# Layer 1 of the mixture of experts: 96 slots per expert instead of 64, and no spare block that is always computed

## The chip, the cores and the metric

One core of a Trainium2 chip runs the whole program. The metric is the time of one execution on the device, in microseconds (us). The span of a profile runs from the first to the last instruction that the profiler recorded.

## What is computed

The reference is a two-block network on 256 tokens of width 1024 (with 256 context tokens in the first block). The part that matters here is the mixture of experts at the end of each of the two layers of the first block. Layer 0 routes 512 tokens (latent and context), layer 1 only the 256 latent ones. Each token goes to 8 of 64 experts, and one shared expert is added for all:

```python
def moe_ffn(h, w_router, e_bias, w_gate, w_up, w_down, s_gate, s_up, s_down):
    scores = jax.nn.sigmoid((h @ w_router).astype(jnp.float32))
    _, idx = lax.top_k(scores + e_bias, TOP_K)              # 8 of 64
    wts = jnp.take_along_axis(scores, idx, axis=-1)
    wts = wts / wts.sum(-1, keepdims=True) * ROUTE_SCALE
    ...
    def expert_block(args):                                  # for each expert, on its tokens
        a = jax.nn.silu(xb @ w_gate[e]) * (xb @ w_up[e])     # 1024 -> 256
        return a @ w_down[e]                                 # 256 -> 1024
    ...
    return routed + shared
```

All of it is float32. One expert has 2048 KB of gate and up weights and 1024 KB of down weights.

## The kernel before, in words

Nobody knows before the run how many tokens an expert gets. So the kernel gives every expert a fixed number of slots, `CAPS[layer]`: 96 in layer 0, 64 in layer 1. Tokens beyond that go to spare blocks of 64 slots, each of which belongs to one expert that overflowed. Four spare blocks (`ALWAYS_SPARE`) are always computed, in both layers, whether they are needed or not; any further ones are computed by a loop at the end of the stage (`general`, with the `body` functions of each engine), which runs only as often as the router's count `n_rest` says.

The order of a layer, in `expert_layer` (L2031):

1. `router_stage` (L934): scores, top 8, the rank of every token within its expert, and from it the row of its result. The vector engine (DVE) does this as a chain of small operations, each of which waits for the one before. L1009 and L1010 are run only where the cap is over 64: they send the tokens of ranks 64 to 95 to the rows of the third part. The rows end in `result_rows` (L1017).
2. `experts_stage` (L1092). GpSimd (POOL) writes the token numbers into a table in device memory, one indirect transfer for 128 of them (L1229); the table is read back, turned, and used to gather the tokens' rows, 128 slots (a "unit") at a time (L1237). Beside that, the tensor engine (PE) computes the shared expert (L1263, L1273).
3. Then the routed experts, as a list of jobs. A "full" job (L1290, L1311) is the first 64 slots of a pair of experts. With 96 slots there is also a "third" job for each pair (L1297, L1319): slots 64 to 95 of both experts, in tiles of 32 columns; four third parts, from two pairs, share a unit. A "spare" job is 64 slots of one expert, by the same lines in tiles of 64 columns. So layer 0 has 32 full, 32 third and 4 spare jobs on 50 units; layer 1 has 32 full and 4 spare jobs on 34 units.
4. `combine_stage` (L1543) gathers the eight results of each token and adds them up.

The order on PE for each job j, written out by hand: turn the gathered rows of a later unit (`turn_for`, L1281), turn the gated activations of job j (`turn_gates`, L1303), gate and up product of job j+1, down product of job j. ScalarE (ACT) copies the turned rows, computes silu, copies half of the down product and issues the stores of results (L1441, one of 512 KB for a full job; L1421, four of 64 KB for a third job, two of 128 KB for a spare one). DVE multiplies silu and up (L1501), copies the turned gated values (L1510) and the other results (L1518, L1523).

The weights come through a ring (`ExpertRing`, L1049) with six places for gate and up weights and four for down weights. SyncE (SP) issues the loads in the order in which places come free: a place is free when the last job that uses the expert has read it, which is the third job where there is one. For a spare block, SP reads the expert's number from a register first (L1194).

At the end of the stage DVE waits until the last small stores have landed (L1526), and the combine stage starts when all engines have met.

Of the kernel before, what the change touches and what calls it, by code (L numbers as in the profile page):

```python
# [21 lines left out]
P = 128  # L22
# [12 lines left out]
N_EXPERTS = 64  # L35
TOP_K = 8
ROUTE_SCALE = 2.5
SPARE = 64
ALWAYS_SPARE = 4
CAPS = (96, 64)  # L40
GRID_W = 64
GRID_ROWS = LAT // GRID_W
NA_HEADS = 8
# [16 lines left out]
class Chain:  # L60


    def __init__(self, eng, sem):
        self.eng, self.sem, self.count = eng, sem, 0
# [35 lines left out]
def copy_on(nc, engine, out, in_):  # L100

    if engine == "v":
        return nc.vector.tensor_copy(out, in_)
    return nc.scalar.activation(out, in_, ACT.Copy)
# [45 lines left out]
def chunk_list(weights):  # L150
    return [weights[c] for c in range(weights.shape[0])]
# [229 lines left out]
def transpose_stage(nc, name, psum, ident, n_groups, pieces, source, drain):  # L381

    with Stage(nc, name) as st:
        transposed, v_drained, s_drained = st.sem("transposed"), st.sem("v_drained"), st.sem("s_drained")
        block = st.block()

        @block.tensor
        def _(pe):
            for j in range(n_groups):
                if j >= NBANKS:  # L390

                    pe.wait_ge(s_drained if j % 2 else v_drained, (j - NBANKS) // 2 + 1)
                for i in range(pieces):
                    src = source(j, i)
                    m, n = src.shape
                    last = nc.tensor.transpose(psum[0:n, j % NBANKS, i * m:(i + 1) * m], src, ident[0:m, 0:m])
                last.then_inc(transposed, 1)

        @block.vector
        def _(dve):  # L400
            for j in range(0, n_groups, 2):
                dve.wait_ge(transposed, j + 1)
                drain("v", j, psum[:, j % NBANKS, :]).then_inc(v_drained, 1)

        @block.scalar
        def _(act):
            for j in range(1, n_groups, 2):
                act.wait_ge(transposed, j + 1)
                drain("s", j, psum[:, j % NBANKS, :]).then_inc(s_drained, 1)
# [478 lines left out]
def spare_blocks(tokens, cap):  # L888

    of_one = -(-(tokens - cap) // SPARE)  # L890
    fewest = (cap + (of_one - 1) * SPARE + 1) / of_one
    return 2 * math.ceil(tokens * TOP_K / fewest / 2)


class Routing:


    def __init__(self, st, tok_tiles, cap):
        self.tok_tiles, self.cap, self.pairs = tok_tiles, cap, N_EXPERTS // 2
        self.main_units = N_EXPERTS * cap // P  # L900
        self.spare, self.thresholds = spare_blocks(tok_tiles * P, cap), -(-(tok_tiles * P - cap) // SPARE)
        shape = [P, tok_tiles, N_EXPERTS]
        self.weight, self.row = st.sbuf("weight", shape), st.sbuf("row", shape)
        self.top = st.sbuf("top", [P, tok_tiles, TOP_K])
        self.result_rows = st.sbuf("result_rows", [P, tok_tiles, TOP_K], mybir.dt.uint32)
        self.share = st.sbuf("share", [P, tok_tiles, TOP_K])
        self.upto = st.sbuf("upto", [P, N_EXPERTS])
        self.spare_expert = st.sbuf("spare_expert", [P, self.spare], mybir.dt.uint32)
        self.n_rest = st.sbuf("n_rest", [P, 1], mybir.dt.uint32)
# [182 lines left out]
def experts_stage(nc, name, psum, ident, ring, cols, inputs, routing, h_dram, who_dram, results, acc):  # L1092
# [5 lines left out]
    tok_tiles, spare, pairs, main_units = routing.tok_tiles, routing.spare, routing.pairs, routing.main_units  # L1098
    tokens = tok_tiles * P
    thirds = routing.cap > SPARE  # L1100
    few = ALWAYS_SPARE
    nd = tok_tiles * 2


# [903 lines left out]
def first_block(nc, i, psum, ident, x, acc, mod_cols, mod_dram, h_dram, who_dram, results):  # L2008
# [8 lines left out]
    def norm_vectors(st, layer, which, starts=True):  # L2017

        gain, shift = (i["ln1_g"], i["ln1_b"]) if which == 0 else (i["ln2_g"], i["ln2_b"])
        gates = [gate(layer, 2 + 3 * which, row) for row in range(2 if layer == 0 else 1)]  # L2020
        return Vectors(nc, st, f"ln{which + 1}_{layer}_vec", [gain[layer], shift[layer]] + gates, starts)
# [9 lines left out]
    def expert_layer(layer, tok_tiles):  # L2031

        with Stage(nc, f"moe{layer}") as st:
            cols = st.sbuf("cols", [P, KD, TOK])
            routing = Routing(st, tok_tiles, CAPS[layer])
            with Stage(nc, f"experts_ahead{layer}") as st2:
                inputs = RouterInputs(nc, st2, i["w_router"][layer], i["moe_bias"][layer], i, layer, who_dram[layer])
                ring = ExpertRing(nc, st2, i["experts"], layer * (N_EXPERTS + 1))
                transpose_stage(nc, f"h2_cols{layer}", psum, ident, KD, tok_tiles, lambda j, t: acc[:, t, j * P:(j + 1) * P],
                                lambda engine, j, bank: copy_on(nc, engine, cols[:, j, 0:tok_tiles * P], bank[:, 0:tok_tiles * P]))  # L2040
                router_stage(nc, f"router{layer}", psum, cols, inputs, routing)
                experts_stage(nc, f"experts{layer}", psum, ident, ring, cols, inputs, routing, h_dram[0:tok_tiles * P, :], who_dram[layer], results, acc)
            combine_stage(nc, f"combine{layer}", acc, routing, results)


    with Stage(nc, "ln1_ahead0") as outer:
        vectors = norm_vectors(outer, 0, 0, starts=False)
        with Stage(nc, "ab_ahead") as ahead:
            cols = [ahead.sbuf(k, [P, KD, TOK], F32R) for k in ("cols_hi", "cols_lo")]
            stream = WeightStream(nc, ahead, "ab_in", chunk_list(i["ab_w_in"]), depth=2)  # L2050
            modulated_cols(nc, "h0", psum, ident, x, cols, mod_cols, 0, 1)
            with Stage(nc, "ab") as st:
                proj = st.sbuf("proj", [P, 4, 3 * BANK])
                split_rows_product(nc, "ab_in", psum, cols, stream, 4, proj)
                out_stream = WeightStream(nc, st, "ab_out", chunk_list(i["ab_w_out"]))
                vectors.start()
                norm_rope_stage(nc, proj, i["qk_gains"], i["rope"])
                with Stage(nc, "ab_qk") as st2:
                    qk = st2.sbuf("qk", [P, 8, TOK])
                    transpose_stage(nc, "qk_t", psum, ident, 8, 4, lambda j, t: proj[:, t, LAT + j * HEAD:LAT + (j + 1) * HEAD],  # L2060
                                    lambda engine, j, bank: copy_on(nc, engine, qk[:, j, :], bank))
                    units = [(h, t) for t in range(4) for h in range(6)]
                    first_key = lambda u: 0 if u[1] < 2 else LAT
                    attention_stage(
                        nc, "ab_att", psum, ident, units,
                        lambda u: [(0, qk[:, u[0], u[1] * P:(u[1] + 1) * P], qk[:, 6 + u[0] // 3, first_key(u):TOK])],
                        lambda u: TOK - first_key(u), lambda u: [], HEAD ** -0.5,
                        lambda u: [proj[:, t, 10 * HEAD + (u[0] // 3) * HEAD:10 * HEAD + (u[0] // 3 + 1) * HEAD] for t in range(first_key(u) // P, 4)],
                        lambda u: acc[:, u[1], u[0] * HEAD:(u[0] + 1) * HEAD], HEAD,
                        idle_fill=results[(N_EXPERTS * CAPS[0] // P + ALWAYS_SPARE // 2) * P:, :])  # L2070
                fourier_stages(nc, psum, proj, cols, i["ab_w_fnet"], i["dft_tokens"], i["dft_channels"])
                split_transpose_stage(nc, "ab_o", psum, ident, 6, 4, lambda j, t: acc[:, t, j * HEAD:(j + 1) * HEAD],
                                      lambda j: cols[0][:, 2 + j, :], lambda j: cols[1][:, 2 + j, :])
                split_rows_product(nc, "ab_out", psum, cols, out_stream, 4, acc)
        experts_input(0, 4, vectors)
    expert_layer(0, 4)


# [583 lines left out]
def program(nc, i, out):  # L2662
    with Stage(nc, "all") as st:
        psum = st.stack.enter_context(nc.psum_tensor("psum", [P, NBANKS, BANK], F32))
        mod_dram = nc.dram_tensor("mod_dram", [DEPTH, 2, 6 * D], F32, kind="Internal").ap()
        h_dram = nc.dram_tensor("h_dram", [TOK, D], F32, kind="Internal").ap()
        results = nc.dram_tensor("results", [N_EXPERTS * CAPS[0] + spare_blocks(TOK, CAPS[0]) * SPARE, D], F32, kind="Internal").ap()
        who_dram = [nc.dram_tensor(f"who_dram{layer}", [P, P], F32, kind="Internal").ap() for layer in range(DEPTH)]
# [47 lines left out]
def shape_tables():  # L2716
# [24 lines left out]
    steps = []  # L2741
    for cap in CAPS:
        first = e * SPARE if cap == SPARE else e // 4 * (4 * cap) + e % 4 * SPARE
# [92 lines left out]
```

## Time and profile before

| | us |
|---|---|
| median of 3 runs | 3682.45 (3678.59 to 3685.77) |
| the profiled execution, its own time | 3681.22 |
| its span | 3679.4 |
| PE busy, share of the span | 2807.9, 76% |
| DVE busy | 1232.2, 33% |
| ACT busy | 807.3, 22% |
| bytes moved | 839.06 MB, mean 228 GB/s |

PE is busy for 76% of the span, but this is an average over stages with different limits. The page's slices show two long stretches in which the DMA engines are busy for 90% or more: about 550 to 1150 us, the experts of layer 0, and about 1600 to 2150 us, the experts of layer 1. In the first PE is also at 90% or more, in the second at 70 to 80%. What a group of instructions waited for stands in the view of waits; an idle time put down to "issue" is one for which the profile shows no releasing instruction.

### The profile page before, as it was taken

How to read it: one execution, taken by the hardware profiler on the slowest of the kernel's cores; microseconds unless marked ns; L12 is line 12 of the kernel's file. 1: busy time of each engine (PE TensorE's matmuls, PEld its weight loads, DVE VectorE, ACT ScalarE, POOL GpSimd, SP SyncE). 2: the span in 40 equal slices, each digit the busy share in tenths (PEclk: the TensorE clock that was granted, in tenths of full speed). 3: DMA queues.
4: the chain of work that ended last, by engine and by line, in shares of the span. 5: the costliest groups of instructions: out<-in, count | busy, mean ns of one | idle time of the engine just before them, and what ended most of it. 6: DMA issues, size and time to landing. Idle time of an engine off the chain costs nothing. (4 is left out here: it accounts for less than half of the span.)

```text
span 3679.4 us, 44183 instructions
## 1 busy us (share of the span) xinstructions
PE 2807.9 (76%) x17836; PEld 1902.8 (52%) x17836; DVE 1232.2 (33%) x1866; ACT 807.3 (22%) x1126; POOL 247.3 (7%) x211
## 2 busy tenths in 40 slices
PE   4557468999996078478878743998648989989799
PEld 3445333344443076242323223985535979987598
DVE  0234441111112634320000024434853445444353
ACT  0114111111110022111111103420122443333343
POOL 0000231000002300020000010000000000000000
PEclk8879789999998589789998976999869999997699
DMA  9614148999997621189999973523022535431342
GB/s 387 257 77 168 40 196 321 421 423 422 421 418 289 205 99 63 67 300 428 427 428 427 427 266 146 205 103 139 25 114 117 206 126 206 159 139 54 130 179 97
DMA packets 125222, 839.06 MB, mean 228 GB/s; under 512 B 33496, under 2 KB 35672, under 8 KB 70904
## 3 DMA queue, kind: packets, MB, share of 16 engines
q1 hardware_dynamic: 87864, 742.20, 49.9%
q0 software_dynamic: 20544, 50.39, 3.7%
q10 hardware_dynamic: 16640, 44.05, 3.1%
q8 instruction: 122, 2.00, 0.2%
q14 instruction: 52, 0.43, 0.0%
HBM read 792.39 MB, written 63.17 MB: 233 GB/s over the span
## 5 line engine op out<-in xcount | busy, mean ns | idle before, releaser
L1290 PE MATMUL psum<-experts_ahead_ring_up,moe_cols 128*64 128x512 f32 x2048 | 457.4, 599 | 0.0
L1834 PE MATMUL psum<-second_x_hi,ffn_up_hi 128*128 128x256 f32 x1408 | 402.2, 286 | 46.1 <-DVE ffn_up_lo L1909 46.1
L1834 PE MATMUL psum<-second_x_lo,ffn_up_hi 128*128 128x256 f32 x1408 | 401.5, 285 | 0.0
L1834 PE MATMUL psum<-second_x_hi,ffn_up_lo 128*128 128x256 f32 x1408 | 401.4, 285 | 0.0
L1311 PE MATMUL psum<-experts_ahead_ring_down,experts_gated_t 128*64 128x512 f32 x1024 | 275.1, 686 | 104.4 <-issue 104.4
L1834 PEld LDWEIGHTS psum<-second_x_hi,ffn_up_hi 128*128 128x128 f32 x1408 | 273.6, 194 | 48.7 <-DVE ffn_up_lo L1909 47.3
L1290 PEld LDWEIGHTS psum<-experts_ahead_ring_up,moe_cols 128*64 128x64 f32 x2048 | 142.4, 138 | 268.9 <-issue 267.0
L1834 PEld LDWEIGHTS psum<-second_x_lo,ffn_up_hi 128*128 128x128 f32 x1408 | 273.6, 194 | 1.4
L1834 PEld LDWEIGHTS psum<-second_x_hi,ffn_up_lo 128*128 128x128 f32 x1408 | 273.4, 194 | 0.0
L1501 DVE TENSOR_TENSOR experts_gated<-experts_silu,psum 128x256 f32<-128x256 f32 (+1 forms) x104 | 38.5, 370 | 618.6 <-ACT experts_silu L1415 618.6
L1909 DVE TENSOR_TENSOR ffn_up_lo<-second_ring_up,ffn_up_hi 128x4096 fp32r<-128x4096 f32 x44 | 194.4, 4425 | 121.8 <-ACT ffn_up_hi L1871 121.8
L1311 PEld LDWEIGHTS psum<-experts_ahead_ring_down,experts_gated_t 128*64 128x64 f32 x1024 | 85.5, 155 | 276.9 <-issue 276.9
L1871 ACT ACTIVATE ffn_up_hi<-second_ring_up 128x4096 fp32r<-128x4096 f32 x44 | 158.5, 3611 | 5.3 <-PEq L87 5.3
L1518 DVE COPY experts_y<-psum 128x512 f32<-128x512 f32 x64 | 44.2, 691 | 330.4 <-PE psum L1311 330.4
L1237 POOL DMA_INDIRECT experts_x_rows<-h_dram,experts_who x84 | 83.2, 990 | 992.9 <-PE psum L1281 968.8
L1297 PE MATMUL psum<-experts_ahead_ring_up,moe_cols 128*32 128x256 f32 (+1 forms) x2304 | 146.5, 381 | 0.0
L1846 PE MATMUL psum<-ffn_down_hi,ffn_gated_hi 128*128 128x512 f32 x352 | 137.4, 390 | 0.0
L1846 PE MATMUL psum<-ffn_down_hi,ffn_gated_lo 128*128 128x512 f32 x352 | 137.4, 390 | 0.0
L1846 PE MATMUL psum<-ffn_down_lo,ffn_gated_hi 128*128 128x512 f32 x352 | 136.9, 389 | 0.0
L1415 ACT ACTIVATE experts_silu<-psum 128x256 f32<-128x256 f32 (+1 forms) x104 | 35.6, 342 | 460.5 <-PE psum L1290 395.2
L1398 ACT ACTIVATE moe_cols<-psum 128x512 f32<-128x512 f32 x168 | 91.2, 595 | 198.5 <-issue 135.8
L1281 PEld LDWEIGHTS psum<-all_ident,experts_x_rows 128*128 128x128 f32 x672 | 74.8, 145 | 87.9 <-issue 70.3
(410 smaller groups left out, 4354.9 us busy)
## 6 DMA issues: line engine op xcount, KB each, us to landing
experts_ahead_ring_up<-in_experts SPq DMA_DIRECT2D x138, 2048.0 KB, 22.7
experts_ahead_ring_down<-in_experts SPq DMA_DIRECT2D x138, 1024.0 KB, 17.8
second_ring_up<-in_ffn SPq DMA_DIRECT2D x44, 2048.0 KB, 9.2
mod_w<-in_w_mod SPq DMA_DIRECT2D x24, 2048.0 KB, 22.6
second_ring_down<-in_ffn SPq DMA_DIRECT2D x44, 1024.0 KB, 5.0
results<-experts_y ACTq DMA_DIRECT2D x64, 512.0 KB, 10.6
second_ring_up<-in_attn_w_qkv SPq DMA_DIRECT2D x9, 2048.0 KB, 7.7
results<-ab_att_zeros SPq DMA_DIRECT2D x28, 512.0 KB, 5.6
```

The costliest lines, as they stand in the source:

```text
L1237: nc.gpsimd.indirect_dma_start(out=x_rows[:, q % 2, :], out_offset=None, in_=h_dram, in_offset=bass.IndirectOffsetOnAxis(ap=who[:, u:u + 1 ...
L1281: last = nc.tensor.transpose(psum[:, TURN + k // 4, (k % 4) * P:(k % 4 + 1) * P], x_rows[:, slot, k * P:(k + 1) * P], ident[:])
L1290: last = nc.tensor.matmul(psum[64 * e:64 * e + 64, bank, :], x[:, k, 64 * e:64 * e + 64], w[:, k, :, :].rearrange("p a n -> p (a n)"), sta ...
L1297: last = nc.tensor.matmul(psum[at:at + size, bank, 0:256].rearrange("p (a n) -> p a n", a=2), x[:, k, who_at:who_at + size], w[:, k, :, h ...
L1311: last = nc.tensor.matmul(psum[64 * e:64 * e + 64, DOWN + half, :], gated_t[:, m, 64 * e:64 * e + 64], ring.down_rows(item)[:, m, half * B ...
L1398: nc.scalar.activation(cols[:, 4 * half:4 * half + 4, slot * P:(slot + 1) * P], psum[:, TURN + half, :].rearrange("p (k n) -> p k n", n=P) ...
L1501: v.tensor_tensor(gated[:, 0:width], silu[:, 0:width], psum[:, UP + j % 2, width:2 * width], ALU.mult).then_inc(gates, 1)
L1518: v.tensor_copy(y[:, f % 2, BANK:D], psum[:, DOWN + 1, :]).then_inc(y_high, 1)
L1834: last = nc.tensor.matmul(psum[:, 2 * m + kind, 0:LAT], w[:, j, k, at], h[:, k, :], start=k == 0 and which == 0, stop=k == KD - 1 and whic ...
L1846: last = nc.tensor.matmul(psum[:, 4 + 2 * t + half, :], g[:, j, m, t * P:(t + 1) * P], w[:, j, m, half * BANK:(half + 1) * BANK], start=kn ...
L1871: nc.scalar.activation(up_hi[:, j, :, :].rearrange("p k n -> p (k n)"), raw_up[:, j, :], ACT.Copy).then_inc(up_his, 1)
L1909: nc.vector.tensor_tensor(up_lo[:, j, :, :].rearrange("p k n -> p (k n)"), raw_up[:, j, :], up_hi[:, j, :, :].rearrange("p k n -> p (k n)" ...
```

## The change

`CAPS` becomes (96, 96) and `ALWAYS_SPARE` becomes a pair, (4, 0), so that layer 0 stays as it is. In layer 1 there are then 32 full and 32 third jobs, no spare job, and 48 units. The loop for further spare blocks stays; its blocks are now numbered from 0 in layer 1.

```diff
-ALWAYS_SPARE = 4
-CAPS = (96, 64)
+ALWAYS_SPARE = (4, 0)
+CAPS = (96, 96)
...
-    def __init__(self, st, tok_tiles, cap):
-        self.tok_tiles, self.cap, self.pairs = tok_tiles, cap, N_EXPERTS // 2
+    def __init__(self, st, tok_tiles, cap, always_spare):
+        self.tok_tiles, self.cap, self.pairs, self.always_spare = tok_tiles, cap, N_EXPERTS // 2, always_spare
...
-    few = ALWAYS_SPARE
+    few = routing.always_spare
...
-            routing = Routing(st, tok_tiles, CAPS[layer])
+            routing = Routing(st, tok_tiles, CAPS[layer], ALWAYS_SPARE[layer])
...
-                        idle_fill=results[(N_EXPERTS * CAPS[0] // P + ALWAYS_SPARE // 2) * P:, :])
+                        idle_fill=results[(N_EXPERTS * CAPS[0] // P + ALWAYS_SPARE[0] // 2) * P:, :])
```

## Rows read from the trace of the kernel before

**Rows 1.** Table by stretch, layer 1: start:end, length, busy per engine, clock, DMA share, GB/s.
```profile
1900.00:2000.00 100.00, 78.55 (x348) 28.89 (x346) 9.22 (x18) 12.39 (x24) 5.93 (x6) 0.91 1.01 428
```

**Rows 2.** Waits of PE in layer 1 (1590 to 2215): total us, times, longest us.
```profile
PE psum L1311 <- issue: 104.4, 30, 8.0
```

**Rows 3.** Timeline of PE in layer 1: start us, us, instruction, idle before it.
```profile
1622.07 9.04 PE L1290 MATMUL psum<-experts_ahead_ring_up,moe_cols 128*64 128x512 f32 x32
...
1632.42 7.09 PE L1290 MATMUL psum<-experts_ahead_ring_up,moe_cols 128*64 128x512 f32 x32
...
1644.12 7.09 PE L1290 MATMUL psum<-experts_ahead_ring_up,moe_cols 128*64 128x512 f32 x32
...
1680.40 5.35 PE L1311 MATMUL psum<-experts_ahead_ring_down,experts_gated_t 128*64 128x512 f32 x16 [4.89 <-issue]
...
2171.06 0.33 PE L1303 MATMUL psum<-all_ident,experts_gated 128*128 128x128 f32 x1
```

**Rows 4.** Table by stretch, layer 0, columns as in rows 1.
```profile
960.00:1060.00 100.00, 100.00 (x768) 39.88 (x767) 14.73 (x32) 15.57 (x32) 7.91 (x8) 1.00 1.02 423
```

**Rows 5.** Waits of PE in layer 0 (560 to 1180), all that it lists.
```profile
PE psum L1281 <- DMA experts_x_rows<-h_dram,experts_who: 8.4, 1, 8.4
PE psum L1281 <- ACT moe_cols L1398: 1.3, 1, 1.3
PE psum L1319 <- DVE experts_gated_t L1510: 0.8, 1, 0.8
```

**Rows 6.** Timeline of PE in layer 0: first job, two pairs, last third, last spares.
```profile
567.64 8.90 PE L1290 MATMUL psum<-experts_ahead_ring_up,moe_cols 128*64 128x512 f32 x32
...
603.71 7.09 PE L1290 MATMUL psum<-experts_ahead_ring_up,moe_cols 128*64 128x512 f32 x32
...
639.68 7.09 PE L1290 MATMUL psum<-experts_ahead_ring_up,moe_cols 128*64 128x512 f32 x32
...
1142.17 0.33 PE L1303 MATMUL psum<-all_ident,experts_gated 128*128 128x128 f32 x1
...
1159.93 0.33 PE L1303 MATMUL psum<-all_ident,experts_gated 128*128 128x128 f32 x1
...
1165.51 0.33 PE L1303 MATMUL psum<-all_ident,experts_gated 128*128 128x128 f32 x1
```

**Rows 7.** Layer 1, 1590 to 2180: gathers' queue (packets, MB); issues (count, KB, landing us).
```profile
q0 software_dynamic: 5334, 8.41, 3.9%
...
experts_ahead_ring_down<-in_experts SPq DMA_DIRECT2D x65, 1024.0 KB, 27.0
...
results<-experts_y_small ACTq DMA_DIRECT2D x8, 128.0 KB, 2.4
experts_x_rows<-h_dram,experts_who POOLq DMA_INDIRECT x34, 10.7
```

**Rows 8.** Layer 0, 560 to 1180, the same columns.
```profile
q0 software_dynamic: 7400, 17.54, 7.4%
...
experts_ahead_ring_down<-in_experts SPq DMA_DIRECT2D x64, 1024.0 KB, 13.0
...
results<-experts_y_small ACTq DMA_DIRECT2D x128, 64.0 KB, 6.8
```

**Rows 9.** Timeline of DVE in layer 1's router.
```profile
1576.91 0.29 DVE L1011 SCALAR_TENSOR_TENSOR router_step<-router_rank,router_base 128x128 f32<-128x128 f32 x1
1577.23 0.29 DVE L1012 TENSOR_TENSOR moe_row<-moe_row,router_step 128x128 f32<-128x128 f32 x1
```

**Rows 10.** Timeline: first gather of each layer's combine; store issues of a spare and a third.
```profile
2182.66 0.96 POOL L1559 DMA_INDIRECT combine_rows<-results,moe_result_rows  x1 [27.96 <-PEq L84]
...
1175.56 0.96 POOL L1559 DMA_INDIRECT combine_rows<-results,moe_result_rows  x1 [26.41 <-PEq L84]
...
2166.32 1.12 ACTq L1421 DMA_DIRECT2D results<-experts_y_small  x2
...
613.44 1.82 ACTq L1421 DMA_DIRECT2D results<-experts_y_small  x4
```

## The prediction, made before the change was run

> **What bounds the kernel now.** The change touches one stage, the experts of layer 1, so I read that stage and took the average over the span for nothing. The page's slices show it as the second long stretch with the DMA engines at 90% or more. The table by stretch gives its steady part [rows 1]: 428 GB/s, DMA share 1.01, PE busy 78.55 of 100 us at a mean granted clock of 0.91. The view of waits says what PE lacks: 104.4 us in 30 waits ahead of the down product, with no releasing instruction [rows 2]. The down product waits for the weight ring, for the values of DVE and for free banks; the engines that do the two last are idle for most of the stage, so it is the ring. The timeline shows one such wait, and behind it the same 16 matmuls take 5.35 us: after an idle time the granted clock is down at 1.2 GHz [rows 3]. So this stage is bound by weight traffic.
>
> Next I looked for a place where the new work already runs: layer 0 has the same 32 pairs with 96 slots. There PE is busy for 100 of 100 us at clock 1.00 [rows 4], and the waits list no ring at all, only three short waits at the stage's start and end [rows 5]. That stage is bound by PE, although its DMA share is 1.02 too: its ring is full, so transfers start when PE frees a place. Layer 0 is a measured model of what layer 1 becomes.
>
> **What the change removes.** Four spare jobs: 4 x (2048 + 1024) KB = 12.58 MB of weights, 29.4 us at 428 GB/s, and eight stores of 128 KB, 1.05 MB [rows 7]. On PE a spare job is 1165.51 - 1159.93 = 5.58 us [rows 6], 22.3 us for four. The two units that fed them go, and SP's register reads of the spare experts' numbers with their wait on the shares. None of these is on the way of a later step once the jobs are gone. The router's table of spare experts shrinks from 32 to 28 entries; that is DVE work beside the listing of the tokens, and I cost it at nothing.
>
> **What it adds.** 32 third jobs, 16 units with them (gather on POOL, eight turns on PE, two copies on ACT), and 128 stores of 64 KB. POOL, ACT and DVE do the same in layer 0 without holding PE up [rows 5]; ACT's four store issues are 1.82 us a job [rows 10] in a period of 18 us, beside PE. Their instructions wait on nothing new, except that ring places are now freed by the third job instead of the full one, so SP's next load waits longer. That also holds in layer 0, where the next weights still come in time.
>
> On PE it is dear. Without waits and at full clock, a pair in layer 1 takes 1644.12 - 1632.42 = 11.70 us [rows 3]. In layer 0 two pairs take 639.68 - 603.71 = 35.97 us, 17.99 for one [rows 6]. So 6.3 us a pair come in, 201 us for 32 pairs. Against it stand what leaves: 104.4 us of waits, 22.3 us of spare jobs, and what the low clock costs. The last I do not estimate, since the whole stage can be taken from layer 0.
>
> DMA must keep up with 17.99 us a pair. Two experts are 6.29 MB; stores are 1.5 units of 512 KB, 0.79 MB; the gathers move the same 8.41 MB as before [rows 7], 0.26 MB a pair, as empty slots are not fetched. Sum 7.34 MB, 17.2 us at 428 GB/s, or 408 GB/s at PE's pace. Layer 0 carries 17.54 MB by its gathers' queue [rows 8], most of it these gathers, so 0.2 to 0.3 MB more a pair, in the same 17.99 us, at 423 GB/s [rows 4], and its down weights land in 13.0 us [rows 8] against 27.0 here [rows 7]. So the ring is covered, by a margin of 4 to 5%.
>
> **The sum.** (a) From the first routed product to the turn of the last job's gates: layer 0, up to its last third job, 1142.17 - 567.64 = 574.53 us [rows 6]; the first product is 9.04 us in layer 1 against 8.90 [rows 3, 6], so 574.67. Layer 1 has now 2171.06 - 1622.07 = 548.99 [rows 3]. Difference +25.7 us. (b) The router runs L1009 and L1010 in layer 1 as well, in the chain that ends in the result rows, and everything up to the first gather waits for that. The two neighbours of the same shape start 0.32 us apart [rows 9], so +0.64; bounds 0 (the stage's end hides it) and 0.9. (c) The tail from the last turn of gates to the first gather of the combine: now 2182.66 - 2171.06 = 11.60 us [rows 3, 10], in layer 0 10.05 [rows 6, 10], both with a spare job last. A third job issues four stores in 1.82 us where a spare issues two in 1.12 [rows 10], so the last leaves 0.70 us later: 12.30. Bounds: 10.05 plus nothing, and 11.60 plus two such steps; that is -1.6 to +1.4. I take +0.7, as the row of this very stage is the nearest. What follows, combine and norm, reads as many rows as before.
>
> Sum: 25.7 + 0.64 + 0.7 = +27.0 us on the profiled execution's 3681.22 us, 3708.3. That execution lies 1.2 us under the median of the runs shown, so for the median 3682.45 + 27.0 = 3709.5 us, +0.73%.
>
> **The rivals.**
>
> *The stage stays bound by DMA* (faster). Then bytes decide: 12.58 MB of weights and 1.05 MB of spare stores go (with the full jobs' stores unchanged), and 32 third jobs store 8.39 MB: net -5.24 MB, -12.2 us at 428 GB/s, with (b) and (c) -10.9 us, 3671.5. It decides from the point at which a pair's 7.34 MB take longer than PE's work on a pair. For it: the DMA share reads 1.01 in both layers. Against it: PE's work, 17.99 us, is that of a stage whose waits list no ring at all [rows 5, 6], and 7.34 MB need 17.2 us. A page bears on it: the Trainium skill, "DMA: Bandwidth & Descriptors", section Specifications, gives one core about 358 GB/s from HBM. By that a pair's 7.34 MB would take 20.5 us (an estimate from that page), DMA would bind before and after, and the change would gain 14.6 us. The trace disagrees with it: this stage moves 428 GB/s over 100 us [rows 1]. So the chance is 4%.
>
> *Waits come back beside the thirds* (slower than forecast). 64 KB stores are in the way of weights, and some ring waits stay: at 400 GB/s a pair takes 18.35 us, +0.36 x 32 = +11.5, 3721. Against it, layer 0 has the same 128 stores [rows 8]. 3%.
>
> *The loop for further spare blocks runs.* Without computed spares, one expert over 96 tokens starts it. A round is serial: a gather (10.7 us to landing [rows 7]), two loads of 3.15 MB (7.3 us each at 428 GB/s), two jobs of 5.6 us, some stores: 40 us or more, so 3750. Routing the reference's own inputs gives 90, 87, 74 and 66 tokens for layer 1's four largest experts and at most 63 for all others: four blocks are needed before, none after. The trace agrees that nothing beyond four ran: 34 gathers are 32 units and two spare ones [rows 7]. 2%.
>
> *No change that can be measured.* The thirds' work fits largely into the 104.4 us of waits and the low clock. The working above has counted both in full, since layer 0's period has neither; it would need a period of 17.2 us. 2%.
>
> **How the numbers follow.** Forecast 89%, rivals 4, 3, 2 and 2%. The range takes the bounds of (b) and (c), about -2.3 to +1 us, 2 us for (a), and 3.5 us for the spread of the runs (3678.59 to 3685.77): 3703 to 3716, somewhat drawn out on the upper side towards the second rival, 3702 to 3717. 0.2%, 7.4 us, is about what a measurement of this kernel can tell from no change: slower by more 94%, same 2%, faster 4%.
>
> **What would show it.** Right: in layer 1 PE is busy for 100 of 100 us at clock 1.00, two pairs take 35.97 us, the ring waits ahead of L1311 are gone (under 5 us), the rate falls to about 408 GB/s, first product to last turn of gates is 574.7 us, and 134 loads of each kind stand where 138 stood. Wrong: waits ahead of L1311 of tens of us (DMA still binds), a period under 17.9 us, an instruction on L1248 (the loop runs), or a time gained or lost outside 1570 to 2215 us.

## The result, and the profile after

The changed kernel takes 3702.77 us (median of 5 runs, 3698.14 to 3708.49) against 3683.64 us for the kernel before in the same set: ratio 1.0052, 95% interval 1.0037 to 1.0066, that is +19.1 us (+13.6 to +24.3). It is slower, by seven tenths of the forecast +27.0 us; the forecast time, 3709.5, was 6.7 us too high, and 3702.77 lies 0.8 us inside the low edge of the range. The profiled execution took 3702.77 us, its span is 3700.9 us (3679.4 before).

Layer 1 in the table by stretch (start:end, length, busy per engine with counts, granted clock, DMA share, GB/s), to be read beside [rows 1]:

```profile
1800.00:1900.00 100.00, 100.00 (x777) 39.90 (x779) 15.18 (x34) 15.32 (x32) 7.94 (x8) 1.00 1.01 409
1900.00:2000.00 100.00, 100.00 (x813) 40.75 (x814) 15.45 (x34) 16.95 (x35) 8.93 (x9) 1.00 1.01 407
```

PE went from 78.55 to 100 of 100 us and the granted clock from 0.91 to 1.00, while the rate fell from 428 to 407 GB/s. It is the picture of layer 0 [rows 4], at a rate some 15 GB/s lower. The DMA share did not move, 1.01: it stays full while fewer bytes move, so here it does not tell which of the two is the bound.

The waits of PE in the stage (1560 to 2230):

```profile
PE psum L1281 <- DMA experts_x_rows<-h_dram,experts_who: 8.2, 1, 8.2
...
PE psum L1281 <- ACT moe_cols L1398: 1.3, 1, 1.3
...
PE psum L1319 <- DVE experts_gated_t L1510: 0.9, 1, 0.9
```

The 104.4 us ahead of L1311 [rows 2] are gone. Of the gathers and the routed jobs three waits stay, those of layer 0 [rows 5]; the lines left out belong to the router, the shared expert and the turn of the token numbers, which come earlier.

PE's timeline, for the terms of the sum [rows 3, 6]:

```profile
1621.29 7.99 PE L1290 MATMUL psum<-experts_ahead_ring_up,moe_cols 128*64 128x512 f32 x32
...
1656.45 7.09 PE L1290 MATMUL psum<-experts_ahead_ring_up,moe_cols 128*64 128x512 f32 x32
...
1692.42 7.09 PE L1290 MATMUL psum<-experts_ahead_ring_up,moe_cols 128*64 128x512 f32 x32
...
2177.62 7.09 PE L1290 MATMUL psum<-experts_ahead_ring_up,moe_cols 128*64 128x512 f32 x32
2184.64 1.92 PE L1319 MATMUL psum<-experts_ahead_ring_down,experts_gated_t 128*32 128x512 f32 x16
2186.49 0.44 PE L1303 MATMUL psum<-all_ident,experts_gated 128*128 128x128 f32 x2
...
2194.04 0.33 PE L1303 MATMUL psum<-all_ident,experts_gated 128*128 128x128 f32 x1
```

Two pairs take 1692.42 - 1656.45 = 35.97 us, to the hundredth what layer 0 takes. From the first routed product to the last turn of gates, which is called the stage from here on, it is 2194.04 - 1621.29 = 572.75 us against 548.99 before: +23.8 us.

The DMA issues of layer 1 (1590 to 2200; count, KB, us to landing), for [rows 7]:

```profile
q0 software_dynamic: 7311, 8.42, 4.0%
...
experts_ahead_ring_down<-in_experts SPq DMA_DIRECT2D x61, 1024.0 KB, 9.5
...
results<-experts_y_small ACTq DMA_DIRECT2D x128, 64.0 KB, 6.5
experts_x_rows<-h_dram,experts_who POOLq DMA_INDIRECT x48, 9.8
```

The gathers move the same 8.4 MB in 48 instead of 34 transfers, so empty slots are not fetched, and down weights land in 9.5 us where they took 27.0. The router now has its two operations more, in the chain, for [rows 9] (timeline of DVE):

```profile
1574.15 0.29 DVE L1007 TENSOR_TENSOR moe_row<-router_rank,experts_ahead_row_steps 128x128 f32<-128x128 f32 x1
1574.47 0.29 DVE L1009 SCALAR_TENSOR_TENSOR router_step<-router_rank,experts_ahead_row_steps 128x128 f32<-128x128 f32 x1
1574.80 0.29 DVE L1010 TENSOR_TENSOR moe_row<-moe_row,router_step 128x128 f32<-128x128 f32 x1
...
1576.62 0.17 DVE L1017 TENSOR_SCALAR moe_result_rows<-moe_top 128x16 uint32<-128x16 f32 x1
```

And the first gather of the combine, for [rows 10]:

```profile
2205.76 0.96 POOL L1559 DMA_INDIRECT combine_rows<-results,moe_result_rows  x1 [35.56 <-PEq L84]
```

### The profile page after: what moved, and what is told of

The parts are those of the page before. It is cut to its first block and busy times, and to the rows that moved or that the text cites. A ratio compares the mean times of both kernels' runs of the same rounds, so it can differ in the third digit from the quotient of the medians.

```text
span 3700.9 us, 49804 instructions
## 1 busy us (share of the span) xinstructions
PE 2937.7 (79%) x20376; PEld 1965.4 (53%) x20376; DVE 1267.0 (34%) x1952; ACT 830.6 (22%) x1182; POOL 259.1 (7%) x225
## 5 line engine op out<-in xcount | busy, mean ns | idle before, releaser
L1501 DVE TENSOR_TENSOR experts_gated<-experts_silu,psum 128x128 f32<-128x128 f32 (+1 forms) x132 | 46.5, 353 | 713.7 <-ACT experts_silu L1415 713.7
L1297 PE MATMUL psum<-experts_ahead_ring_up,moe_cols 128*32 128x256 f32 (+1 forms) x4224 | 249.0, 381 | 0.0
L1311 PE MATMUL psum<-experts_ahead_ring_down,experts_gated_t 128*64 128x512 f32 x1024 | 233.8, 598 | 0.0
L1297 PEld LDWEIGHTS psum<-experts_ahead_ring_up,moe_cols 128*32 128x32 f32 (+1 forms) x4224 | 135.2, 111 | 92.4 <-issue 10.9
L1398 ACT ACTIVATE moe_cols<-psum 128x512 f32<-128x512 f32 x196 | 106.4, 594 | 324.5 <-issue 269.3
L1237 POOL DMA_INDIRECT experts_x_rows<-h_dram,experts_who x98 | 97.3, 993 | 1026.8 <-PE psum L1281 1000.4
L1415 ACT ACTIVATE experts_silu<-psum 128x128 f32<-128x128 f32 (+1 forms) x132 | 43.5, 329 | 483.8 <-PE psum L1290 402.9
L1311 PEld LDWEIGHTS psum<-experts_ahead_ring_down,experts_gated_t 128*64 128x64 f32 x1024 | 67.8, 136 | 136.0 <-issue 136.0
L1281 PEld LDWEIGHTS psum<-all_ident,experts_x_rows 128*128 128x128 f32 x784 | 86.9, 144 | 98.4 <-issue 81.2
```

The costliest lines, as they stand in the source:

```text
L1237: nc.gpsimd.indirect_dma_start(out=x_rows[:, q % 2, :], out_offset=None, in_=h_dram, in_offset=bass.IndirectOffsetOnAxis(ap=who[:, u:u + 1 ...
L1281: last = nc.tensor.transpose(psum[:, TURN + k // 4, (k % 4) * P:(k % 4 + 1) * P], x_rows[:, slot, k * P:(k + 1) * P], ident[:])
L1297: last = nc.tensor.matmul(psum[at:at + size, bank, 0:256].rearrange("p (a n) -> p a n", a=2), x[:, k, who_at:who_at + size], w[:, k, :, h ...
L1311: last = nc.tensor.matmul(psum[64 * e:64 * e + 64, DOWN + half, :], gated_t[:, m, 64 * e:64 * e + 64], ring.down_rows(item)[:, m, half * B ...
L1398: nc.scalar.activation(cols[:, 4 * half:4 * half + 4, slot * P:(slot + 1) * P], psum[:, TURN + half, :].rearrange("p (k n) -> p k n", n=P) ...
L1415: nc.scalar.activation(silu[:, 0:width], psum[:, UP + j % 2, 0:width], ACT.Silu).then_inc(silus, 1)
```

## The experiments

All times are against the kernel before on the same chip. The length of the stage, read from each kernel's own timeline of PE as above, is the sharper number, since the time of a run also moves outside of it; each length comes from one profile.

| kernel | stage, us | median, us | before, us | ratio (95% interval) |
|---|---|---|---|---|
| before | 548.99 | | 3683.64 | |
| the change | 572.75 | 3702.77 | 3683.64 | 1.0052 (1.0037 to 1.0066) |
| the change again | 572.35 | 3703.65 | 3679.96 | 1.0066 (1.0053 to 1.0079) |
| 96 slots, spares back | 598.07 | 3726.21 | 3679.96 | 1.0130 (1.0116 to 1.0145) |
| the change, half loads | 573.16 | 3700.45 | 3679.96 | 1.0059 (1.0046 to 1.0072) |
| before, half loads | 401.68 | 3531.92 | 3679.12 | 0.9602 (0.9586 to 0.9618) |
| thirds 7 of 8 | 558.88 | 3691.35 | 3679.96 | 1.0033 (1.0021 to 1.0046) |
| thirds 6 of 8 | 548.25 | 3679.40 | 3679.12 | 0.9999 (0.9990 to 1.0009) |
| thirds 4 of 8 | 547.02 | 3676.48 | 3679.12 | 0.9990 (0.9981 to 1.0000) |
| 64 slots, no spares | 507.60 | 3640.04 | 3679.12 | 0.9899 (0.9882 to 0.9915) |
| 64 slots, spares early | 539.63 | 3670.17 | 3680.00 | 0.9976 (0.9960 to 0.9991) |
| 64 slots, spares by the loop | (506.29, without them) | 3735.90 | 3680.00 | 1.0155 (1.0140 to 1.0171) |

**The change again.** No edit.

> The changed kernel, unchanged, timed again beside the kernel before. The first five runs gave +19.1 us (interval of the ratio 1.0037 to 1.0066, so +13.6 to +24.3); the forecast was +27.0. Theory A (the stage costs what PE's work says, and the difference to the forecast lies outside the stage, in parts that both kernels share): the stage from the first routed product to the last turn of gates is again 572.7 us within 1.5 us, and the time before and after the stage moves from run to run by some us; ratio 1.005 to 1.007. Rival B (the forecast of +27 was right and the first runs were low): ratio over 1.007.

+24.3 us by the ratio. The stage is the same within 0.4 us, as theory A has it. The changed kernel's two medians lie 0.9 us apart; it is the kernel before that moved, from 3683.64 to 3679.96 us, and in the two later sets below it is at 3679.12 and 3680.00. So +19.1 is more likely low than +24.3 high. The two intervals overlap from 1.0053 to 1.0066, +19 to +24 us: the forecast of +27.0 is too high by the first set and within the second's interval (+19.5 to +29.1).

**Is PE the bound with 96 slots, and were weights the bound with 64?** The same edit in both kernels takes weight traffic away and leaves every instruction of PE in place:

```diff
     def load_up(self, sp, item, place):
         j = item % self.up_depth
-        sp.dma_start(self.up[:, j, :], self.weights[place][:, 0:4 * D]).then_inc(self.up_loaded[j], 16)
+        n = 2 * D if self.first > 0 and item >= self.up_depth else 4 * D
+        sp.dma_start(self.up[:, j, 0:n], self.weights[place][:, 0:n]).then_inc(self.up_loaded[j], 16)
```

> The changed kernel, but in layer 1 only half of each expert's gate and up columns is loaded from the seventh item on (the other half of the place keeps old weights, so the layer's output is left wrong): 1.05 MB less per expert, 2.1 of 7.34 MB per pair, all instructions of PE as they are. Theory (PE is the bound): no change against the changed kernel, -3 to +1 us, stage 572.7 us, rate about 292 GB/s. Rival (the stage is still bound by weight traffic, the PE rows only look full): 29% less to move, -100 us or more.

> The kernel before, but in layer 1 only half of each expert's gate and up columns is loaded from the seventh item on (the layer's output is left wrong); all instructions of PE as they are. Theory (with 64 slots the stage is bound by weight traffic): 2.1 of 7.1 MB per pair fall away, 11.6 us a pair at 428 GB/s, which is what PE needs (11.70 us); the waits of 104.4 us and the low clock go with them, -125 to -145 us against the kernel before, stage 549 to about 405 to 425 us. Rival (the waits ahead of the down product come from the copies of ScalarE and VectorE or from the order of the queues): near 0.

In the changed kernel the stage stays at 573.16 us, with the traffic down to 283 to 302 GB/s (292 expected) and room in the DMA share; one stretch of its table:

```profile
1800.00:1900.00 100.00, 100.00 (x811) 40.53 (x811) 15.30 (x33) 15.25 (x32) 7.91 (x8) 1.00 0.77 283
```

In the kernel before it goes from 549.0 to 401.7 us, -147 us, a little more than the -125 to -145 expected. Its waits and its table:

```profile
PE psum L1312 <- issue: 3.9, 1, 3.9
```
```profile
1800.00:1900.00 100.00, 100.00 (x496) 37.67 (x496) 12.73 (x25) 17.64 (x34) 8.89 (x9) 1.00 1.01 422
```

The waits ahead of the down product go from 104.4 to 3.9 us (the line is one further down in this kernel) and the clock is back at 1.00. So weights were the bound with 64 slots, and are not with 96. This is the step on which the forecast stands, and it holds.

**How far is PE the bound?** The gate and up product of a third job is cut in its depth, with all transfers as they are (n is 7, 6 and 4):

```diff
-                for k in range(KD):
+                depth = n if kind == "third" and tok_tiles == 2 else KD
+                for k in range(depth):
...
-                                                 w[:, k, :, h * P:(h + 1) * P], start=k == 0, stop=k == KD - 1)
+                                                 w[:, k, :, h * P:(h + 1) * P], start=k == 0, stop=k == depth - 1)
```

> The changed kernel, but the gate and up product of a third job in layer 1 sums over seven of the eight parts of the width (one eighth of that product is left out): 8 of 64 matmuls, 0.45 us a job less on PE, transfers as they are. Theory (PE is the bound): -14.3 us against the changed kernel, one to one; about +5 us against the kernel before. Rival (DMA sets the pace): 0, with ring waits that take up the 14 us.

> The changed kernel, but the gate and up product of a third job in layer 1 sums over six of the eight parts of the width (a quarter of that product is left out): 0.90 us a job less on PE. With seven of eight the stage went from 572.6 to 558.9 us. Theory (PE is the bound until DMA is met at about 537 us of stage, from the 12.2 us of bytes that the change takes out of the 549.0 us): again one to one, stage 545 us, -27 us against the changed kernel. Rival (DMA is met at 17.2 us a pair, a stage of 550 us): no more than -23 us, with the first ring waits.

> The same with four of eight parts (half of that product is left out): 1.80 us a job less on PE, 57 us in all. Theory (DMA takes over): the stage stops at DMA's floor, 537 us (rival floor 550), -36 us (rival -23) against the changed kernel and not -57; DMA rate back at about 428 GB/s, ring waits of some 15 to 35 us. This is the forecast's rival, the change as it would be if DMA were the bound: about -11 us against the kernel before. If nothing but PE mattered: -57 us.

With seven of eight parts the stage is 13.7 us shorter than the mean of the two runs of the change (572.55), one to one with the 14.3 us taken off PE, and no ring wait appears. With six it is 24.3 shorter, not 28.7, and the first ring waits are there:

```profile
PE psum L1312 <- issue: 2.7, 3, 1.3
```

With four it is 25.5 shorter, where PE has 57 less to do. Waits and a stretch of this one:

```profile
PE psum L1312 <- issue: 23.1, 19, 2.6
```
```profile
1800.00:1900.00 100.00, 93.41 (x647) 36.97 (x643) 15.67 (x35) 16.07 (x35) 8.89 (x9) 1.00 1.02 425
```

At 425 GB/s weights bind again, at a stage of 547 to 548 us. I had expected 537 from the bytes that the change removes; 550, from 17.2 us a pair, was the better number. So the margin by which PE is the bound is 25 us of 573, 4.4%, and the change as it would be with weights as the bound gives 0.9990, hardly a gain that this measurement can tell from none. The margin is that of a whole stage, which starts with full ring places: in the last run PE keeps its own pace, 16.3 us a pair, for nine pairs, and the 22 pairs behind them (1764.85 to 2151.90 us) take 17.6 us each, with their waits and what the clock loses in them, against 17.99 in the changed kernel. In a longer stage the margin would be 2 to 4%, an estimate from this period and from 7.34 MB at 425 GB/s, 17.3 us.

**The two halves of the change.** One kernel has 96 slots and puts the spare jobs back (`ALWAYS_SPARE = (4, 4)`). The other keeps 64 slots and drops the spare jobs, and also the loop:

```diff
-CAPS = (96, 96)
+CAPS = (96, 64)
...
+            if tok_tiles == 2:
+                return
             used = eng.value_load(routing.n_rest[0:1, 0:1], min_val=0, max_val=(spare - few) // 2)
```

> 96 slots in layer 1, but the four always computed spare blocks are put back: one half of the change alone. Theory (PE is the bound with 96 slots): four spare jobs of 5.58 us and about two more turns of 0.93 us lengthen the stage by 22 to 25 us against the changed kernel, so +41 to +50 us against the kernel before, with no waits ahead of the down products, as DMA has the slack of the whole stage to load 12.58 MB. Rival (DMA is the bound with 96 slots too): 12.58 MB at 408 GB/s, +31 us or more against the changed kernel, with ring waits at the end.

> The other half of the change alone: layer 1 keeps 64 slots, and its four spare jobs and the loop behind them are left out (61 tokens of overflow are not computed). Theory (this stage is bound by weight traffic): 12.58 MB less at 428 GB/s, -29 us; or, as the last three spare jobs run when all weights are there, at PE's 5.6 us each, -22 us at least. Rival (the spares were covered by other waits): -10 us or less.

With 96 slots, four spare jobs cost 598.07 - 572.55 = 25.5 us, near what PE needs for them (22.3 us and two turns of 0.93; its first product also took 9.10 us, 1.1 to 1.5 more than in the change), and no ring wait appears. With 64 slots, to drop them gives 41.4 us of stage and 39.1 us of time, more than the 29 us of their weights that I had expected. Taken in this order the +23.8 us of the change are -41.4 us for the spares and 572.75 - 507.60 = +65.2 us for the thirds. What the spares are worth hangs on the other half: 25.5 us beside thirds, 41.4 without.

**Why the spares cost more than their bytes.** At the end of the kernel before, and of the one without spares, PE's timeline reads:

```profile
2148.09 5.43 PE L1311 MATMUL psum<-experts_ahead_ring_down,experts_gated_t 128*64 128x512 f32 x16 [8.01 <-issue]
...
2171.06 0.33 PE L1303 MATMUL psum<-all_ident,experts_gated 128*128 128x128 f32 x1
```
```profile
1622.48 9.05 PE L1292 MATMUL psum<-experts_ahead_ring_up,moe_cols 128*64 128x512 f32 x32
...
2130.08 0.44 PE L1305 MATMUL psum<-all_ident,experts_gated 128*128 128x128 f32 x2
2131.43 3.65 PE L1313 MATMUL psum<-experts_ahead_ring_down,experts_gated_t 128*64 128x512 f32 x16 [0.91 <-DVE experts_gated_t L1512]
```

The last pair's down product starts 2148.09 - 1622.07 = 526.0 us after the first product before, and 2131.43 - 1622.48 = 509.0 us without spares: 17 us later, with a ring wait of 8.01 us. Behind it the spare jobs run one after the other for 23 us. So I moved the four jobs, in the kernel before, from behind the 32nd pair to behind the 16th:

```diff
-        jobs = [("full", p) for p in range(pairs)]
+        cut = 16
+        jobs = [("full", p) for p in range(cut)]
...
     jobs += [("spare", s) for s in range(few)]
+    if not thirds:
+        for p in range(cut, pairs):
+            unit_order.append(p)
+            first_job.append(len(jobs))
+            last_job.append(len(jobs))
+            jobs.append(("full", p))
...
```

> The kernel before (64 slots, four spare jobs in layer 1), but layer 1 runs the four spare jobs after the 16th pair instead of after the 32nd; items, ring places and loads are renumbered to that order. Nothing is left out. Leaving the spares out took 41.4 us off the stage, though their bytes are worth only 31.8 us (13.6 MB at 428 GB/s). Theory (at the end of the list they also cost a serial stretch: their gate and up loads are queued ahead of the last pair's down weights, and four jobs of 5.6 us then run when DMA has little left): in the middle they cost their bytes alone, stage 507.6 + 31.8 = about 539 us, -10 us against the kernel before, ratio about 0.997. Rival (the position does not matter, 41 us is what four more jobs cost a stage bound by weights): 549 us, no change.

```profile
1620.62 7.97 PE L1309 MATMUL psum<-experts_ahead_ring_up,moe_cols 128*64 128x512 f32 x32
...
2160.25 0.44 PE L1322 MATMUL psum<-all_ident,experts_gated 128*128 128x128 f32 x2
```

The stage is 2160.25 - 1620.62 = 539.6 us, as expected, and the time 0.9976 (0.9960 to 0.9991) of the kernel before, -8.8 us (the interval reaches from -15 to -3). In the middle the four jobs cost 32.0 us against the kernel without them, which is their bytes; at the end they cost 41.4. This version, with nothing left out, is faster than both kernels, by a quarter of a per cent than the one before. That a job costs less in the middle is shown; how the 17 us ahead of the last pair's down product come about, by the order of the loads as expected above, is argued from the order and the one wait.

**The loop for further spare blocks.** Only `CAPS = (96, 64)` in the changed kernel, so that four blocks go through the loop in two rounds:

> 64 slots in layer 1 and no spare job that is always computed, so the loop for further spare blocks runs, two rounds of two blocks. Nothing is left out. Leaving the blocks out altogether gave -39 us against the kernel before. Theory (a round is serial: gather, two loads of 3.15 MB each after the other's use, two jobs, stores): 40 us or more a round, so at least +41 us against the kernel before, and slower than the changed kernel. Rival (the rounds are cheap, since no other work competes): 15 us a round, -10 us.

+55.9 us against the kernel before; against the kernel without spares some 95 us for two rounds, 47 to 48 us each. The waits of PE show half of it:

```profile
PE psum L1281 <- DMA experts_x_rows<-h_dram,experts_who_now: 25.2, 2, 13.9
PE psum L1297 <- DMA experts_ahead_ring_down<-in_experts: 21.4, 2, 10.8
```

Each round waits for its gather and for the second block's weights, which are loaded only when the first block's down product is done.

## Why the prediction was right, point by point

**The bound before: right.** The half loads took 147 us off this stage; the ring it was, not the copies.

**Layer 0 as the model: right.** The period of two pairs came out as 35.97 us, the clock at 1.00, the rate at 407 to 409 GB/s for 408, the loads of each kind at 134, and no instruction of the loop's body appears. "The ring is covered, by a margin of 4 to 5%" is what the cut thirds measured, 4.4%, over the whole stage. The price behind it, 17.2 us a pair, was a little low: once weights bound, a pair took 17.6.

**Term (a), +25.7 us: measured +23.8.** Two pieces were missed. Layer 0's stretch up to its last third has one turn of rows that belongs to its spare units:

```profile
1124.88 7.09 PE L1290 MATMUL psum<-experts_ahead_ring_up,moe_cols 128*64 128x512 f32 x32
...
1133.76 1.09 PE L1281 MATMUL psum<-all_ident,experts_x_rows 128*128 128x128 f32 x8
```

In layer 1 the second-last turn of gates follows the thirds' down product at once (2184.64, 2186.49 above). From the last full job's gate and up product to the last turn it is 1142.17 - 1124.88 = 17.29 us there [rows 6] and 2194.04 - 2177.62 = 16.42 here, 0.87 us less. And the first product took 7.99 us and not 9.04, as the granted clock rose earlier in it (mean over its first 9 us 0.89, before 0.78); in the second run of the change 7.59 (0.94). 0.87 + 1.05 = 1.92 us is the whole difference to 574.67. Only the first piece belongs to the change. The second is chance: over the twelve profiles the first product takes 7.6 to 9.1 us, with 64 slots as with 96.

**Term (b), +0.64 us: right in its own place, not settled beyond it.** From L1007 to L1017 the router takes 1576.62 - 1574.15 = 2.47 us, 1.83 before (1578.41 - 1576.58). From there to the first product it is 44.67 us against 43.66 before, but over the profiles with full loads this way takes 42.3 to 44.7 us with 96 slots and 43.3 to 45.2 with 64. Whether the 0.64 us arrive can't be told.

**Term (c), +0.7 us: measured +0.1.** 2205.76 - 2194.04 = 11.72 us against 11.60. Over the six profiles that end with a third the mean is 11.75, over the three that end with a spare 11.56. The four store issues cost about 0.2 us more at the end than two.

**The sum.** (a) and (c) as measured and (b) as far as L1017 make +24.5 us. The second set has +24.3 by its ratio, +23.7 by its medians. In this pair of profiles the span grew by 21.5 us only. The rest lies in code that both kernels share: the last common instruction ahead of the router starts at 1560.74 us in the profile of before and at 1558.08 in this one, and the stretch from the combine to the end is 1.6 us shorter; against these 4.3 us stand 1.2 that the way from that instruction to the first product took more, beside the 0.64. Over all the profiles here the first of these moves from 1556.1 to 1561.3 us and the second from 1491 to 1499 us. "A time gained or lost outside 1570 to 2215 us" was named as a sign of being wrong; these are such times, but they move as much from profile to profile, whichever the kernel.

So the mechanism was right and the sum some 3 us high. The other part of the 6.7 us is the ground that it stood on: 3682.45 us from three runs, where 40 later runs of the kernel before, in three sets on three chips, have medians of 3679.1 to 3680.0. The range's own bounds, added straight, reach down to 3701 (its "-2.3" leaves out the lower bound of (b)), and it was put at 3702. That the time lies inside it, by 0.8 us, is in part luck.

**The rival on the faster side: excluded, and its price was wrong.** "The stage stays bound by DMA" was to give -10.9 us, from 5.24 MB less to move. With four of eight parts of the thirds' product it came about nearly as described, and gave 0.9990, -2.6 us by the medians. The term that was mis-sized is the account by bytes alone: the spares cost 41.4 us for 31.8 us of bytes, since they stood last, and thirds cost 547.02 - 507.60 = 39.4 us for 8.39 MB, 19.7 us at 425 GB/s. Of the second, 4.2 us lie behind the start of the last full job's gate and up product (14.69 us to the end of the stage with thirds, 10.46 without). That ring places are freed later may be a part of the other 15 us; it was not measured.

**The other rivals.** The waits did not come back beside the thirds. A round of the loop was put at 40 us or more and is 47 to 48. "No change that can be measured" is excluded by both sets, whose intervals start at +13.6 and +19.5 us. It is what six of eight parts gave, 0.9999, at a period of PE of 17.1 us, as the forecast had said that it would need 17.2.

## What to carry to other kernels

If another stage of the kernel already runs the shape that a change brings in, take its period and its waits as the model, and then go through the model's first and last cycle for work that the new stage does not have. Where two limits lie 4% apart, work that fits into the waits of one is not free: here it was covered up to the other limit and paid one to one from there. Extra jobs whose inputs are known early are better put into the middle of a stream of loads than behind it, where loads are the bound: the same four jobs cost 32 us there and 41 at the end.

## What was not expected of the hardware

One core, with the fast clock granted throughout, kept PE at 100 of 100 us and DMA at 421 to 425 GB/s at the same time (the kernel before with half loads, layer 0, and the change with six of eight parts of the thirds' product). The transfers did not slow PE measurably: two pairs take 35.97 us at 283 to 302 GB/s, at 409 GB/s and in layer 0 at 423 GB/s. Whether a busy PE slows the transfers by the little that is left, 425 against 428 GB/s, no run here shows, since the mix of transfers differs too.
